# Constant products on TensorE during its waits between stages

### What is the reference?

```python
for i in range(DEPTH):
    f = swiglu(rmsnorm(h, ffn1_pre_g[i]), ffn1_w_gate[i], ffn1_w_up[i], ffn1_w_down[i])
    h = h + 0.5 * rmsnorm(f, ffn1_post_g[i])
    m = mixer(rmsnorm(h, mix_pre_g[i]), w_in[i], ...)
    ...
```

### Which lines change?

A helper multiplies the 128x128 identity by the first 256 columns of the constants, in float32, `count` times, into the first half of a PSUM bank that holds nothing at that moment. It is called on TensorE at twenty places of the program; no other instruction is touched. With the loops, it makes 364 products in an execution. A place with 26 stands before most stream turns; smaller counts stand before other waits, and one of 8 before the group sums of the mixer.

```diff
+            def warm(bank, count):
+                for _ in range(count):
+                    mm(PS[:, bank, 0:256], cst("ident"), con[:, 0:256], start=True, stop=True, skip_group_check=True)
...
                 ssd_output(7)
+                warm(0, 8)
                 end_run()
...
                 n.due("acc_read")
+                warm(6, 16)
                 zero_acc(4)
...
             with n.loop(pe, DEPTH, "layer"):
+                warm(4, 16)
                 pe.wait_ge(s["gains_in"], n.due("gains_in", 16 * 10))
...
                 ffn(rows=True)
+                warm(4, 26)
                 turn_stream(scaled, "scaled_ready")
                 mixer()
+                warm(0, 26)
                 turn_stream(scaled, "scaled_ready")
                 ffn()
...
-            def attention(heads):
+            def attention(heads, wait):
...
+                    if p == 0:
+                        warm(6, wait)
                     turn(p)
...
-            attention(heads_a)
+            attention(heads_a, 26)
...
+            warm(4, 26)
             turn_stream(H, "h_ready")
             ffn()
+            warm(4, 26)
             turn_stream(H, "h_ready")
...
             end_run(waiting=True)
+            warm(0, 14)
             swap(rope_at[10])
             pe.wait_ge(s["roped"], n.due("roped", 2))
-            attention(heads_b)
+            attention(heads_b, 8)
...
+            warm(4, 26)
             turn_stream(H, "h_ready")
...
             last.then_inc(s["logits"], n.one("logits"))
+            warm(6, 8)
             pe.wait_ge(s["masks_ready"], n.due("masks_ready"))
...
             last.then_inc(s["ranks"], n.one("ranks"))
+            warm(6, 16)
             pe.wait_ge(s["routed"], n.due("routed"))
...
                 gather(turned=False)
                 zero_sum()
+                warm(6, 18)
                 pe.wait_ge(s["x_ready"], n.due("x_ready", 2))
...
                 step(turns=True)
                 turn_hidden()
                 n.due("moe_silu")
+                warm(3, 12)
                 down()
                 scatter_sum(0)
```

### Where does the old version spend its time?

One profiled execution on the slowest core, in us unless ns is written; L12 is line 12 of the kernel. 1 busy time (PEld: TensorE's weight loads), 2 busy tenths in 40 slices (PEclk: granted clock), 3 DMA queues, 4 the chain that ended last, 5 costly groups with the idle time before them and its releaser, 6 DMA issues.

```text
span 3234.4 us, 55445 instructions
## 1 busy us (share of the span) xinstructions
PE 2979.0 (92%) x22709; PEld 2763.9 (85%) x22709; DVE 2232.5 (69%) x2614; ACT 1674.7 (52%) x1838; POOL 74.2 (2%) x68
## 2 busy tenths in 40 slices
PE   8988899989989889898989988988779999999997
PEld 7988898979989888888889987988579989999996
DVE  5778975655556779857555554555568888888887
ACT  4444566334444454563344444443456666666665
POOL 0000003000000000030000000000000000000000
PEclk9998999999999988999999998999889999999998
DMA  7553342446545533433555553545089999999996
GB/s 233 165 157 104 94 133 90 157 141 199 178 157 178 175 105 93 131 106 118 170 167 177 181 170 112 187 156 183 1 288 310 318 343 342 319 318 337 347 319 212
DMA packets 485886, 619.87 MB, mean 192 GB/s; under 512 B 31841, under 2 KB 436211, under 8 KB 485747
## 3 DMA queue, kind: packets, MB, share of 16 engines
q1 hardware_dynamic: 485747, 617.90, 58.3%
HBM read 616.81 MB, written 1.05 MB: 191 GB/s over the span
## 4 chain that ended last, share of the span: by engine, by line
PE 77%; DVE 13%; ACT 5%; issue 3%; DMA 1%; DVEq 0%; SPq 0%; ACTq 0%
PE PS L602 12%; PE PS L603 12%; PE PS L604 12%; PE PS L655 11%; PE PS L882 5%; PE PS L884 5%; PE PS L883 5%; DVE w_lo L1575 3%; PE PS L1064 3%; PE PS L1065 2%; PE PS L1066 2%; ACT w_hi L1139 2%; ACT w_hi L1506 1%; PE PS L1076 1%; PE PS L784 1%
## 5 line engine op out<-in xcount | busy, mean ns | idle before, releaser
L602 PE MATMUL PS<-x_hi,w_hi 128*128 128x256 f32 x3360 | 976.7, 291 | 13.1 <-DVE x_lo L2042 7.1
L603 PE MATMUL PS<-x_hi,w_lo 128*128 128x256 f32 x3360 | 967.2, 288 | 0.0
L604 PE MATMUL PS<-x_lo,w_hi 128*128 128x256 f32 x3360 | 966.1, 288 | 0.0
L1575 DVE TENSOR_TENSOR w_lo<-raw,w_hi 128x2048 fp32r<-128x2048 f32 x313 | 711.6, 2288 | 333.6 <-ACT w_hi L1139 332.9
L1139 ACT ACTIVATE w_hi<-raw 128x2048 fp32r<-128x2048 f32 x313 | 598.5, 1913 | 398.3 <-PE PS L655 249.1
L602 PEld LDWEIGHTS PS<-x_hi,w_hi 128*128 128x128 f32 x3360 | 662.9, 197 | 24.7 <-issue 12.0
L603 PEld LDWEIGHTS PS<-x_hi,w_lo 128*128 128x128 f32 x3360 | 663.0, 197 | 1.9
L604 PEld LDWEIGHTS PS<-x_lo,w_hi 128*128 128x128 f32 x3360 | 661.7, 197 | 0.0
L882 PE MATMUL PS<-w_hi,x_hi 128*128 128x256 f32 x1488 | 429.6, 289 | 8.4 <-DVE x_lo L2225 6.7
L884 PE MATMUL PS<-w_lo,x_hi 128*128 128x256 f32 x1488 | 421.8, 283 | 0.0
L883 PE MATMUL PS<-w_hi,x_lo 128*128 128x256 f32 x1488 | 421.7, 283 | 0.0
(11 more groups left out here) (393 smaller groups left out, 4098.0 us busy)
## 6 DMA issues: line engine op xcount, KB each, us to landing
raw<-in_w_gu_moe_dram SPq DMA_DIRECT2D x98, 1024.0 KB, 8.5
XC<-in_w_gu_moe_dram SPq DMA_DIRECT2D x80, 1024.0 KB, 9.6
raw<-in_w_in_dram SPq DMA_DIRECT2D x64, 1024.0 KB, 5.8
raw<-in_w_down_moe_dram SPq DMA_DIRECT2D x48, 1024.0 KB, 8.6
raw<-in_ffn_w_gate_dram SPq DMA_DIRECT2D x44, 1024.0 KB, 5.4
raw<-in_ffn_w_up_dram SPq DMA_DIRECT2D x44, 1024.0 KB, 6.7
raw<-in_ffn_w_down_dram SPq DMA_DIRECT2D x44, 1024.0 KB, 5.0
G<-in_w_down_moe_dram SPq DMA_DIRECT2D x40, 1024.0 KB, 9.5
```

The lines of the kernel that those rows point to most:

```text
L602: mm(dst, w_hi[:, slot, w0:w0 + P], hi, start=start, stop=False, skip_group_check=True)
L603: mm(dst, w_lo[:, slot, w0:w0 + P], hi, start=False, stop=False, skip_group_check=True)
L604: return mm(dst, w_hi[:, slot, w0:w0 + P], lo, start=False, stop=True, skip_group_check=True)
L1575: tt(w_lo[:, slot, :], raw[:, slot, :], w_hi[:, slot, :].bitcast(F32), SUB)\
```

### How fast was the old version?

| | |
|---|---|
| median of 3 runs | 3229.38 us (3227.72 to 3231.2) |
| the profiled execution's own time | 3236.26 us |
| its span | 3234.4 us |
| TensorE products busy | 2979.0 us (92%), 22709 records |
| VectorE, ScalarE busy | 2232.5 us (69%), 1674.7 us (52%) |
| mean granted clock of TensorE | 0.953 |
| TensorE, VectorE, ScalarE on the chain that ended last | 77%, 13%, 5% |

### What was expected?

It took in-order TensorE as the bound: bridging waits keeps its clock up, but products exceeding a wait delay the stage. Terms 1+7+2-2-3-4.5-2-0.5 sum to -2 us, giving 3227 us, range 3214 to 3239.

### Faster or slower?

New time over old: 1.0039, so close to no change.

| | before | after |
|---|---|---|
| median | 3229.56 us (3227.72 to 3234.2) | 3242.33 us (3239.71 to 3247.71) |
| span of the profiled execution | 3234.4 us | 3240.2 us |
| its mean granted clock | 0.953 | 0.979 |
| TensorE idle in its span | 255.4 us | 150.3 us |

The ratio of after to before is 1.0039 (95% interval 1.0029 to 1.0049): the change costs some 13 us. The clock rose, the waits filled, and the kernel became slower. The two profiled executions lie only 5.8 us apart, because the one of before took 3236.26 us, 7 us over its median; a sum of places read from these two traces therefore comes out smaller than the measured difference.

A forecast was written before the change was run, and what follows sets the result against it.

The forecast's parts named there:

- six turns before the router: Stream turns with 26 products each: transposes start 3.3 us late but win back 1.8, products 1.6; about +1 us for six.
- group sums of the mixer, two layers: Eight products before the mixer's group sums meet no wait and delay the chain by 3.4 us in each layer: +7 us.
- kernel's start: Sixteen products at the start of the kernel cost perhaps +2 us while weights land.
- second layer's start: Sixteen products at the start of the second layer save 2 us.
- output projections, two layers: The products before the output projection bring nothing.
- first attention: After a wait of 8.00 us, four groups of about 1.97 us halve, against 3.4 us of overshoot: -3 us.
- second attention, with the rotations before it: The second attention gains a little: -0.5 us, with no working given.
- router to the first gate: The gather's 6.43 us at half clock halves, with router before and first gate behind: -4.5 us after overshoots.
- last down projection: The last down projection, at half clock after a wait of 5.08 us, wins 2 us.
- the price of a product: Each added fp32 product of 256 columns costs TensorE 0.44 us at full clock; twenty-six take 11.4 us.
- The prediction's strongest way to another outcome: Overshoots stand while VectorE and ScalarE, pacing the stages' starts, swallow the faster products: about 3239 us; no separate chance given.

### Why was the prediction wrong?

The prediction was 3227 us with a range of 3214 to 3239; the kernel took 3242.33, against 3229.56 before. Set beside what the profiled executions of before and after show, place by place, its terms are:

| place | put at, us | in the traces, us |
|---|---|---|
| six turns before the router | +1 | +2.4 |
| group sums of the mixer, two layers | +7 | +6.0 |
| kernel's start | +2 | +2.5 |
| second layer's start | -2 | -0.6 |
| output projections, two layers | 0 | -2.4 |
| first attention | -3 | -2.4 |
| second attention, with the rotations before it | -0.5 | +3.6 |
| router to the first gate | -4.5 | -0.3 |
| last down projection | -2 | -2.7 |
| where nothing was added | none | -0.2 |
| sum | -2 | +5.9 |

The traces' sum is smaller than the 12.8 us between the medians, because the profiled execution of before, 3236.26 us, was longer than any of the timed ones. The steps that failed most are the second attention and the router with the gather, 4 us each.

**The main cause.** TensorE takes its products in order, and constant products where it has little or no wait delay everything behind them. Three places are such: before the group sums of the mixer, in the second attention, and at the start of the layers (one loop, so that the second layer's start, which has a wait, goes with the first's). Alone these make the kernel before slower by 0.43%, some 14 us (3246.57 against 3231.97 us on the same chip); the prediction had 6.5 us for them. Without them the whole change measures 0.9992 of before (0.9983 to 1.0002), so the rest brought some 3 us, not clear of the noise, where the prediction had 8.5. Within the whole change the seven turns, where 26 products last 11.4 us in a wait of 8.1 to 8.4, eat the gain of the rest: without them the change measures 1.0002, and with 18 in place of 26 it measures 0.9970, while the change itself measures 1.0039. On their own, though, the turns' products cost nothing that can be measured (1.0003). Products in the remaining waits alone bring 0.9947 (3215.07 against 3232.19 us); their own places show some 7 us of that, and the rest arose where nothing was added.

**Right: the price of a product and the group sums.** The prediction counted 0.44 us for a float32 product of 256 columns, from the group sums in the trace, and so 11.4 us for 26. The trace after has 52 records in 11.38 us. It put the group sums at 3.4 us in each layer; run alone they cost 3.5 and 3.4. The Trainium skill states, in "TensorE: Matmul & The Clock Gate", Part 2 (What happens when you issue a matmul), that matmuls stay in program order; by that, no product behind a constant one can pass it, and the trace after agrees: the group sums begin 3.6 us after the constant products do, and not before.

**Right in size: two waits.** It expected 3 us from the first attention and 2 from the last down projection; the traces show 2.4 and 2.7.

**Wrong in size: the output projections and the second layer's start.** At the output projections it expected nothing, and each brought 1.2 us. The second layer's start was to save 2 us; it saved 0.6, and nothing in the kernel with the three places alone.

**Wrong: the second attention, put at -0.5 us.** The prediction expected a small gain from the eight products there and gave no working for it. TensorE in the trace before, at the scores and the transposes behind them:

```profile
2264.24 2.08 PE L917 MATMUL PS<-XC 64*128 64x256 f32 x8 [3.26 <-ACT work L1428]
2266.24 1.97 PE L926 MATMUL PS<-con,work 128*128 128x128 f32 x8
```

The transposes follow the scores at once, so the products, which go between the two, had no wait at all; the wait of 3.26 us lies ahead of the scores, and the granted clock is down when the products begin. They took 5.67 us in the change, and 5.08 us in the kernel with the three places alone, instead of the 3.5 us of eight products at the full clock; there the stage fell 3.4 us behind.

**Wrong: router and gather, put at -4.5 us.** The turn and the router's products for the logits won 1.8 us, and from the masks to the first gate 1.5 of them were lost again. The 32 logit products of 8 columns ran at the full clock, the view shows no idle time around them, and right behind them the granted clock fell. TensorE's timeline of the trace after there, and a view of it by stretches (length, then busy time of TensorE, its weight loads, VectorE, ScalarE and GpSimd, then the granted clock, and the share and rate of the transfers):

```profile
2348.28 3.74 PE L1022 MATMUL PS<-prm,work 128*128 128x8 f32 x32
2351.88 5.39 PE L603 MATMUL PS<-con 128*128 128x256 f32 x16
...
2365.12 3.73 PE L1044 MATMUL PS<-work,H 128*128 128x128 f32 x32
```

```profile
2348.00:2352.00 4.00, 3.97 (x36) 3.73 (x35) 0.00 (x0) 2.98 (x5) 0.00 (x0) 1.00 0.00 0
2352.00:2356.00 4.00, 4.00 (x13) 3.21 (x13) 3.14 (x20) 0.20 (x1) 0.00 (x0) 0.59 0.00 0
2356.00:2360.00 4.00, 4.00 (x25) 3.67 (x24) 1.20 (x4) 0.00 (x0) 0.00 (x0) 0.98 0.00 0
```

So the eight products before the masks ran mostly at half clock and took 5.39 us in a wait of 2.83. The gather behind them (the last line of the timeline) did speed up, from 6.43 to 3.73 us, and that brought nothing. ScalarE splits the first down chunk before it copies the gathered tokens, and waits for that chunk to land. ScalarE's row before, then after:

```profile
2362.55 1.28 ACT L1506 ACT_TABLE_LOAD   x1 [14.46 <-DMA raw<-in_w_down_moe_dram]
```

```profile
2371.78 1.28 ACT L1526 ACT_TABLE_LOAD   x1 [16.83 <-DMA raw<-in_w_down_moe_dram]
```

That load is issued only when the routing is done, at 2355.36 us before and at 2363.33 after, and lands 7.2 and 8.5 us later. In the trace before, the gather ended at 2362.16 us, 0.4 us ahead of that row, so nothing hung on it. The prediction took the wait before the gate for a matter of TensorE's chain, and it was a transfer's.

**Wrong in size: the turn, put at +1 us for the six before the router.** It let the transposes win back 1.8 us and the first products 1.6 of a delay of 3.3 us; by these terms a turn costs nothing (-0.1 us), so the sum's +1 was not their outcome. The traces show 2.4 us for the six. Measured from the last product of the stage before, the first product of the next begins after 12.7 us without constant products, after 14.5 with 26 and after 11.6 with 18. The transposes begin 3.0 us later with 26, so the transposes win back 1.1 us, not 1.8, because the copies of ScalarE and VectorE stand between them and the first product: TensorE then waits 1.2 us for a copy, where it waited 0.6 before. The prediction's strongest way to another outcome, that VectorE and ScalarE swallow the faster products altogether, did not hold: with 18 products the first product begins 1.1 us sooner than with none. What the products win back is no fixed amount, since it depends on when the clock comes back where nothing was added. At the four turns inside the layers the trace that the prediction used had the granted clock back after 16.4 to 17.4 us, each time behind the first product. In three other traces with the same bare turns it was back after 11.3 to 12.4 us, ahead of the first product, in 7 of 12 cases, and then the products have nothing to win. Both cases stand in one execution, of the change without the turns' products. Its four microseconds from 12.0 us after the mixer's last product, in the first layer and in the second (length, then busy time of TensorE, then the granted clock, and the share and rate of the transfers):

```profile
728.20:732.20 4.00, 3.44 (x16) 0.50 0.93 315
1639.40:1643.40 4.00, 3.32 (x25) 1.00 0.90 304
```

So the prediction read its gain off the case with the most to win, which its one trace showed four times out of four, and the three others five times out of twelve. The same page of the Trainium skill says, in Part 1 (The HAM clock gate), that the ramp varies from run to run, by some 500 ns, because it depends on where in a free-running period the work lands. The traces agree that it varies, but here it varies by more: the turn from the mixer had the clock back after 17.9 us in the first layer of that execution and after 11.3 us in the second. By that rule a gain read off one execution is one draw.

**What stays open.** The turns' products alone cost nothing that can be measured (1.0003), and the other waits' alone bring 0.53%; together they bring 0.08%. Between the profiled executions of the other waits alone and of both sets, 17.8 us apart, some 7 us arise at the turns, where the bare ones had the clock back early. Most of the rest arises in the mixers, at the second layer's start and at the end of the second attention, where neither adds a product and the clock falls at other moments. Why it falls at one moment in the one kernel and at another in the other was not settled, and neither was whether another execution of the same kernel would fall there again, since each kernel has one trace.

### What carries over to other kernels?

A product that keeps the clock up costs its full time on an engine that works in order, so count it against the wait that the trace shows at that very instruction, and let it end before the wait does: at seven waits of 8.1 to 8.4 us, going from 11.4 to 7.9 us of products made this kernel 0.7% faster. Put none where the next instruction follows at once, and expect nothing where a transfer ends the wait. A gain from the clock should be read from several passes and traces, since the moment at which the clock returned differed between them by up to 6.6 us at one and the same turn, more than the gain.

### What did the hardware show that was not expected?

- The granted clock fell to half right behind 3.7 us of products of 8 columns each, with TensorE busy in 3.97 of the 4 us: a row of busy time was no guarantee of the full clock.
- Across the four traces with bare turns, one and the same turn, from the first layer's mixer, had the granted clock back 11.3, 17.3, 17.4 or 17.9 us after the last product before it.
- A mean granted clock of 0.979 went with 3242 us, 0.953 with 3230 and 0.968 with 3215: a higher clock did not order the kernels by time.
